# A four-layer decoder trunk on 8 cores: earlier gate weights, state updates on all partitions, another order within the heads

## The edit

Three things. In the first pass of layers 0 and 2 the fourth block of output weights goes to slot 8 and is issued, with the first half of the gate weights, in head 6; the second half of the gate weights and the embedding weights follow in head 7, the latter in slot 3. `vs` and `Am` of the sample updates have 128 partitions instead of 16, zero beyond the samples (rows 16 to 31 of `vs` are copied along and meet zeros of `Am`). The words of the first pass's heads have a new order.

```diff
 HEAD = (
-    "qq0+ vz4 ktr1 ve4 att0 am0 ra0 tp1- vz5 rb0 rs0 ra1 re0 ve5 qf0+ rs1 vz6 qs0+ att1 "
-     "rb1 am1 ra2 qr0+ re1 vz7 ve6 ve7 qq1+ rs2 qt0+ qf1+ ra3 tl0 rs3 vz0+ rb2 vz1+ qk0+ "
-     "qs1+ re2 ve0+ tp0 ve1+ vz2+ qr1+ rb3 qt1+ w0 re3 ve2+ vz3+ ve3+ tl1 ktr0+ w1 qk1+",
+    "qq0+ vz4 ve4 ktr1 att0 am0 tp1- ra0 rs0 vz5 rb0 re0 att1 ra1 ve5 qf0+ rs1 vz6 qs0+ "
+     "qr0+ am1 rb1 ra2 re1 ve6 vz7 ve7 rs2 qq1+ qt0+ qf1+ ra3 vz0+ rs3 rb2 vz1+ qk0+ qs1+ "
+     "ve0+ re2 tl0 tp0 vz2+ ve1+ qr1+ rb3 qt1+ re3 ve2+ w0 vz3+ w1 tl1 ve3+ qk1+ ktr0+",
...
 def wo_slot(i, p, a, b):
-    return (1, 3, 8, 4)[2 * a + b] if p == 1 and i % 2 == 0 else 2 * a + b
+    if i % 2 == 1:
+        return 2 * a + b
+    return ((0, 1, 2, 8), (1, 3, 8, 4))[p][2 * a + b]
...
     if p == 0:
         if word == "w0" and 2 <= h <= 4:
             yield wo[(h - 2) // 2][h % 2]
+        if word == "w1" and h == 6:
+            yield wo[1][1]
+            yield "w", (("wg", i, p, 0), 4)
         if word == "w0" and h == 7:
-            yield wo[1][1]
-            yield "w", (("wp", i, p), 6)
-            yield "w", (("wg", i, p, 0), 4)
+            yield "w", (("wg", i, p, 1), 5)
         if word == "w1" and h == 7:
-            yield "w", (("wg", i, p, 1), 5)
+            yield "w", (("wp", i, p), 3)
...
-            vs = sa("vs", [16, 256], BF16)
+            vs = sa("vs", [128, 256], BF16)
...
-        Am = C45[0:16, :].bitcast(BF16).rearrange("p (a c) -> p a c", c=128)
+        Am = C45[:, :].bitcast(BF16).rearrange("p (a c) -> p a c", c=128)
...
-                    nc.scalar.copy(out=vs[:, :], in_=ring[slot(key)][0:16, 0:256]).then_inc(s_va, 1)
+                    nc.scalar.copy(out=vs[0:32, :], in_=ring[slot(key)][0:32, 0:256]).then_inc(s_va, 1)
...
+                if h == 0:
+                    nc.vector.memset(vs[32:64, :], 0.0)
+                    nc.vector.memset(vs[64:128, :], 0.0)
+                    nc.vector.memset(Am, 0.0)
...
-                if kind == "wo" and t == 3:
+                if kind in ("wo", "wp") and t == 3:
...
-                tt(out=Am, in0=kkST[:, :].unsqueeze(1).to_broadcast([16, 16, 128]), ...
+                tt(out=Am[0:16], in0=kkST[:, :].unsqueeze(1).to_broadcast([16, 16, 128]), ...
```

More of the change, by code:

```diff
@@ L1471, in so @@
                     dve.wait_ge(s_og, OG[sample_before(c) + (8,)])
-                stt(out=osb[:, :], in0=vs[:, :], scalar=qks[:, 0:1], in1=ring[slot(key)][0:16, 0:256], op0=ALU.mult, op1=ALU.add).then_inc(s_e[slot(key)], 1)
+                stt(out=osb[:, :], in0=vs[0:16, :], scalar=qks[:, 0:1], in1=ring[slot(key)][0:16, 0:256], op0=ALU.mult, op1=ALU.add).then_inc(s_e[slot(key)], 1)
             def sfin(i, p, h):
@@ L1734, in sprep @@
                     pool.wait_ge(s_r, R[("su",) + sample_before(c) + (7,)])
-                tt(out=Am, in0=kkST[:, :].unsqueeze(1).to_broadcast([16, 16, 128]), in1=csb[0:16, C_ID:C_ID + 16].unsqueeze(2).to_broadcast([16, 16, 128]), op=ALU.mult).then_inc(s_amk, 1)
+                tt(out=Am[0:16], in0=kkST[:, :].unsqueeze(1).to_broadcast([16, 16, 128]), in1=csb[0:16, C_ID:C_ID + 16].unsqueeze(2).to_broadcast([16, 16, 128]), op=ALU.mult).then_inc(s_amk, 1)
             def tl(i, p, h, q):
```

## The computation

```python
for i in range(DEPTH):
    hn = rmsnorm(h, norm_mix[i])
    if i % 2 == 0:
        y, S = hgrn2_mixer(hn, s_hgrn[j], w_in_a[j], lbs[j], gnorm_a[j], w_out_a[j])
    else:
        y, vt = chunk_mlp_mixer(hn, ...)
    h = h + y
    gate = jax.nn.sigmoid(rmsnorm(h, norm_ple[i]) @ w_ple_gate[i])
    h = h + gate * (p[i] @ w_ple_proj[i])

# hgrn2_mixer, per head (8 heads, 128 keys, 256 values):
#   S_t = diag(f_t) S_{t-1} + k_t v_t^T ,  o_t = S_t^T q_t
# for a prompt in chunks, for a sample one step:  S = f * S + k v^T
```

## Where the time went without the edit

| | |
|---|---|
| median of 3 runs | 2813.81 us (2813.0 to 2878.74) |
| time of the profiled execution | 2831.17 us |
| its span on the slowest core (core 4) | 2830.1 us |
| spans of the 8 cores | 2775.7 to 2830.1 us |
| TensorE (PE) busy | 2563.8 us, 91% |
| VectorE (DVE) busy | 1747.7 us, 62% |
| ScalarE (ACT) busy | 1342.8 us, 47% |
| GpSimd (POOL) busy | 650.7 us, 23% |
| PE share of the chain that ended last | 68%; "issue" 8%, DMA 6% |

### Profiler output for the unedited kernel

One profiled execution on the slowest core, in us unless ns is written; L12 is line 12 of the kernel. 1 busy time (PEld: TensorE's weight loads), 2 busy tenths in 40 slices (PEclk: granted clock), 3 DMA queues, 4 the chain that ended last, 5 costly groups with the idle time before them and its releaser, 6 DMA issues.

```text
span 2830.1 us, 48478 instructions; the slowest of 8 cores (2775.7 to 2830.1 us)
## 1 busy us (share of the span) xinstructions
PE 2563.8 (91%) x14956; PEld 1254.0 (44%) x15234; DVE 1747.7 (62%) x2855; ACT 1342.8 (47%) x3159; POOL 650.7 (23%) x890
## 2 busy tenths in 40 slices
PE   4999899998998899997899899979989998999887
PEld 2444344444454444443444444434534444544443
DVE  3666345755776455755788744566468886446654
ACT  4666255324676365335555535622345554373223
POOL 1334110001344110012344421000224444200002
PEclk9889899999999999998999999999999999999999
DMA  6583451821584252734677724275057776045621
GB/s 134 79 128 63 75 92 37 144 49 23 109 141 74 52 105 49 130 95 133 164 196 189 237 70 87 50 122 111 1 123 185 193 208 209 11 94 96 115 61 46
DMA packets 61705, 302.89 MB, mean 107 GB/s; under 512 B 7056, under 2 KB 13456, under 8 KB 37520
## 3 DMA queue, kind: packets, MB, share of 16 engines
q0 software_dynamic: 31552, 188.79, 37.9%
q1 hardware_dynamic: 29904, 110.98, 11.5%
HBM read 427.38 MB, written 61.15 MB: 173 GB/s over the span
## 4 chain that ended last, share of the span: by engine, by line
PE 68%; DVE 11%; issue 8%; DMA 6%; ACT 5%; POOL 1%; DVEq 0%; ACTq 0%; SPq 0%; POOLq 0%; another core or an unknown queue 0%
PE pR L1017 14%; PE pR L830 12%; PE pR L931 12%; PE pR L1005 7%; PE pR L802 7%; PE pR L955 7%; DMA w<-lnraw 2%; DMA w<-WG 2%; PE pTr L786 2%; PE pP L969 1%; DVE C L1348 1%; PE pP L860 1%; DVE htok L1293 1%; DVE w L1462 1%; PE pO L877 1%
## 5 line engine op out<-in xcount | busy, mean ns | idle before, releaser
L830 PE MATMUL pR<-w,hn 128*128 128x512 bf16 (+1 forms) x2112 | 521.8, 392 | 13.5 <-DMA w<-WAVZ 7.9
L1017 PE MATMUL pR<-hn,w 128*128 128x512 bf16 x1993 | 462.1, 384 | 38.9 <-DVE C L1586 36.0
L931 PE MATMUL pR<-w,gT 128*128 128x512 bf16 x1989 | 470.1, 387 | 10.0 <-DMA w<-WO 4.5
L1066 ACT ACTIVATE junk<-hx 128x1024 bf16<-128x1024 f32 x144 | 152.2, 1057 | 426.3 <-DVE hx L1484 250.3
L830 PEld LDWEIGHTS pR<-w,hn 128*128 128x128 bf16 (+1 forms) x2176 | 205.2, 100 | 258.1 <-issue 85.1
L1017 PEld LDWEIGHTS pR<-hn,w 128*128 128x128 bf16 x2048 | 195.8, 99 | 258.1 <-issue 48.9
L931 PEld LDWEIGHTS pR<-w,gT 128*128 128x128 bf16 x2048 | 200.8, 100 | 242.4 <-issue 25.9
L1293 DVE SCALAR_TENSOR_TENSOR htok<-hx,rsn,C 128x1024 bf16<-128x1024 f32 x120 | 154.0, 1283 | 247.7 <-POOL rsn L1695 247.7
L802 PE MATMUL pR<-hn,w 128*128 128x512 bf16 x978 | 249.6, 401 | 16.5 <-ACT hn L1071 7.8
L955 PE MATMUL pR<-w,hn 128*128 128x512 bf16 x1000 | 238.6, 390 | 14.7 <-DMA w<-WG 11.2
L1005 PE MATMUL pR<-w,hn 128*128 128x512 bf16 (+1 forms) x1062 | 237.1, 379 | 5.1 <-DMA w<-WBV 3.4
(11 more groups left out here) (202 smaller groups left out, 4053.7 us busy)
## 6 DMA issues: line engine op xcount, KB each, us to landing
w<-WAVZ POOLq DMA_DIRECT2D x32, 1024.0 KB, 11.7
w<-WBUZ POOLq DMA_DIRECT2D x32, 1024.0 KB, 10.3
w<-st_in SPq DMA_DIRECT2D x28, 1024.0 KB, 8.8
ss_out<-w SPq DMA_DIRECT2D x28, 1024.0 KB, 4.9
w<-WO POOLq DMA_DIRECT2D x24, 1024.0 KB, 13.9
w<-WAQF POOLq DMA_DIRECT2D x32, 512.0 KB, 6.6
w<-WBV POOLq DMA_DIRECT2D x16, 1024.0 KB, 12.7
snb<-st_in POOLq DMA_DIRECT2D x32, 512.0 KB, 7.1
```

Source lines behind the costliest of these rows:

```text
L830: ins = mm(pp[0:M, :], lhsT=hn[:, kt, lt * 128:lt * 128 + M], rhs=w[:, kt, :], start=(kt == 0), stop=(kt == 7))
L931: ins = mm(pp[:, :], lhsT=gT[:, a, 128 * lt:128 * lt + 128], rhs=w[:, a % 8, :], start=(a == 0), stop=(a == 15))
L1017: ins = mm(pp[:, :], lhsT=w[:, kt, off:off + 128], rhs=hn[:, kt, 512 * b:512 * b + 512], start=(kt == 0), stop=(kt == 7))
L1066: fn(out=junk[:, :], in_=hx[:, lt, :], func=AF.Square, scale=1.0 / 32.0, accum_out=ssn[:, n % 16:n % 16 + 1]).then_inc(s_sq, 1)
```

## A guess before measuring

The prediction took TensorE, busy 91% of the span, as the bound where the change acts. It summed 22 us at the layer ends and 18 us in the state updates: 2814 - 40 = 2774 us, range 2752 to 2802 us.

## Measured

Change in run time: -1.1%.

| | before | after |
|---|---|---|
| median of 5 runs | 2813.81 us | 2788.59 us |
| ratio, with its 95% interval | | 0.989 (0.985 to 0.993) |
| mean of the cores' spans in the profile | 2791.0 us (cores 0 to 3) | 2768.0 us (8 cores) |

The change makes the kernel 1.1% faster, by some 25 us. Four cores of the profiled execution before (4 to 7) were granted only 0.81 of the clock between 100 and 200 us, so spans and the first stage of before are those of cores 0 to 3, and cores 6 and 7 of two later runs, with the same low clock there, are left out in the same way.

The account below looks back on a forecast made before the run.

Parts of the forecast that it names:

- The ends of the layers: First pass, ends of mixer layers 0 and 2: earlier weight issue removes waits and lost clock, 15 + 7 = 22 us.
- waits for weights: TensorE's waits of 5.5 and 2.7 us in layer 0, 5.8 us in layer 2, all gone: some 15 us.
- products at the lower clock: First pass, layers 0 and 2: about sixteen products behind the waits run at lower clock, costing 3.5 us more per layer.
- The order of the heads: First pass's heads: TensorE waits for almost nothing in their middle, so the new order wins little; counted as zero.
- The state updates: Second pass: about 0.25 us lost around each of 128 16-row pairs, up to 32 us; 18 us counted after VectorE's share.
- the 18 us for the updates: Second pass's state updates: gain counted from up to 32 us, after VectorE, over 80% busy there, takes part back.

## Afterwards

### Why the prediction was right, and which of its terms were not

**The main cause.** The kernel became 25 us faster mainly because the fourth block of output weights and the gate weights of the first pass are issued one head earlier. With that alone the kernel took 2798.48 us, where the kernel before took 2816.92 us beside it (ratio 0.9934, 0.9914 to 0.9954), so it is 18 of the 25 us, and the ends of layers 0 and 2 (from the first output product to the last embedding product; what lies ahead of it is the layer's mixer) fell from 117.0 and 115.2 us to 104.9 and 104.5 us.

**The ends of the layers: right in cause and size.** The prediction counted 15 us of waits for weights and 7 us of products at the lower clock, 22 us. The two ends gave 23.3 us. The waits were no longer there, and sixteen gate products took 3.62 us where eight had taken 3.57 us; the granted clock around them was 0.53 before and 1.00 after.

**A step that was left out.** The prediction took nothing back for this part. Moving the embedding weights into slot 3 made the next layer's load into that slot wait for the last embedding product. GpSimd, which takes its work in order in this trace, stood 12.15 us, a small norm operation behind it came late, and TensorE waited 3.63 us at the start of the next mixer. The mixers of layers 1 and 3 grew from 179.9 and 179.6 us to 182.8 and 183.1 us, 6.4 us in all. With that one load issued later, and nothing else changed, they were at 179.6 and 180.1 us.

**The order of the heads: right within a few us.** It was counted as zero. Alone it gave 2817.34 us beside 2816.92 us, ratio 1.0005 (0.9989 to 1.0021). The first pass's mixers of layers 0 and 2 were 1.9 us longer each with it, and 2.2 and 1.1 us longer in the changed kernel, of which up to 1 us each is also seen without it.

**The state updates: right in cause, too large in size.** The prediction said that switching between products on 16 and on 128 rows costs TensorE about 0.25 us around each of 128 pairs of updates, up to 32 us, and that VectorE takes 14 us of it back. The loss is real, but it was read from one pair: 0.15 us of the 0.25 us was the product ahead of that pair, which took 0.26 us. With all rows in use the product at that place still takes 0.26 us; only the pair itself went from 0.31 to 0.22 us. Behind products of 512 columns the loss ahead of a pair was 0.10 us. Over the two mixers TensorE's time outside its waits fell from 279.0 to 268.5 us and from 276.1 to 266.3 us, 20 us in all, which is 0.16 us per pair. That is the term that was mis-sized: 32 us read, 20 us there.

Its waits grew from 36.4 to 44.1 us and from 27.5 to 34.5 us, 15 us in all, close to the 14 us that were counted. The mixers themselves fell from 315.5 to 312.7 us and from 303.4 to 301.1 us, 5.1 us. The run with 128 rows alone put the whole effect on the kernel's time at 8 to 17 us (ratio 0.9955, 0.9938 to 0.9971); 2 us of that are in the end of layer 2, and the rest is not traced.

That 14 us fitted is luck in part, since half of what was taken back had a cause that the prediction did not have. It knew VectorE's amount of work. But TensorE's new timing moved one of VectorE's products (khat) against GpSimd's scaling of the queries, so that nine of sixteen took 2.08 us instead of 0.69 us, 12.5 us more on VectorE, and TensorE's wait for the evacuation of its products (og) in one mixer grew from 1.7 to 6.7 us. With the two kept apart, that wait was 1.9 us, and the 128 rows were worth 6.5 and 6.2 us per mixer against the same kernel with 16 rows, instead of 2.8 and 2.3 us. With half of VectorE's updates left out, which also removes the overlap, they were worth 8.3 and 9.6 us.

The Trainium skill, page "SBUF — State Buffer", section "Who interferes with whom", states that a VectorE instruction with two inputs in SBUF contends with a GpSimd instruction that reads SBUF, and that the later one is blocked. The trace of 128 rows alone agrees on the block: 2.09 us is close to the two GpSimd operations' 0.69 and 0.68 us and VectorE's own 0.69 us, 2.06 us. It does not agree on who is blocked: by the records VectorE began 0.21 us earlier and was the one that waited in nine cases of ten; in the tenth, with the same lead, GpSimd waited. With a lead of 0.52 us, before the change, VectorE ran in its 0.69 us in all ten. In the first pass of the kernel before, most products of this kind on another tile began 0.10 us after a GpSimd operation of 1.89 us and took 2.34 us; there the later one waited, as the page has it.

**The sum.** 2774 us was predicted and 2788.59 us measured, inside the range from 2752 to 2802 us; 15 us lie between them. By stages, 6 us were lost at slot 3, 13 of the 18 us for the updates did not arrive in their mixers, and the first pass's mixers with the new order took 3 us more. Against that stand 1 us more at the ends of the first pass's layers, 2.5 us at the second pass's end of layer 2, and some 4 us in the stages behind and between, where the two-valued time of the second pass's layer 3 has a part.

### What to carry to other kernels

When a weight load is moved to another slot, follow not only the moved load but also the next load into the slot it takes: an engine that issues in order stands still there, with all small work behind it. Before a gain on TensorE is counted, look at what its neighbours will then do at the same moment; compare the mean duration of the same instruction on VectorE before and after, since an instruction that grew with the same shape is an overlap and not more work. An engine whose busy time grew by more than its new instructions take is the first sign of it. And read the cost of a pattern over a whole stage, or compare the same place before and after: one pair gave 0.25 us here where the mean of 128 was 0.16 us.

### What the runs showed of the hardware that was not expected

- A pair of products on 16 rows among products on 128 rows cost TensorE 0.16 us more than a pair on 128 rows, (279.0 - 268.5) / 64, though its weight loads and products have the same number of columns.
- The khat product was slow in exactly nine of sixteen cases on every core, in every run with 128 rows and the full VectorE in which GpSimd was not held back: a lead of 0.3 us more or less decided it. In the kernel before, the overlap was already there in the first pass: 14 of 16 khat products from the other tile (C) took 2.12 to 2.35 us instead of 0.69 us, beside a GpSimd operation. No run took that overlap away.
- In the second pass the mixer of layer 1 takes either about 205 or about 219 us, core by core, in every kernel, and that of layer 3 often too. The waits of VectorE in it, core 1 of the kernel after (218 us; the like line is missing on core 0, which took 205 us):

```profile
DVE gT L1582 <- DMA w<-lnraw: 10.7, 2, 9.0
```

PE waits there for VectorE's C 14.2 us on core 1 and 6.4 us on core 0. This mixer puts 12 us between the two cores, and in all they ended 26 us apart (2776.4 and 2750.2 us), which is as large as the whole change. Why the small load lands late on some cores was not tried.
